# The b/a projection of a DeltaNet block: high and low weight halves in one stationary tile

## The chip, the cores and the metric

One core of a Trainium2 chip runs the whole block in one launch. The metric is device time in microseconds (us) of one execution, from the first to the last instruction of the program and the little that lies around it; where several runs are taken, the median counts. Engines are called by their short names: PE is the matrix engine TensorE, PEld its loading of the stationary operand, DVE is VectorE, ACT is ScalarE, POOL is GpSimd, and SP issues most of the transfers (DMA).

## The reference, cut to what matters

512 positions and 16 meta tokens in front of them (528 in all) go through one mixer layer of width 2048. One input projection `proj = xn @ w_in` feeds all branches; 32 of its 14,368 columns are b and a, one number for each position and head of the gated DeltaNet:

```python
proj = xn @ w_in
u_pool, z_pool, q, k, v, z_dn, b, a, gate_pool, gate_dn = jnp.split(proj, splits, axis=-1)
...
beta = jax.nn.sigmoid(b.astype(jnp.float32))
g = -jnp.exp(A_log) * jax.nn.softplus(a.astype(jnp.float32) + dt_bias)
...
gcum = jnp.cumsum(g, axis=-1)
```

From beta and the running sums of g come the decay factors that the eight pairs of heads use later. Everything is float32.

## The kernel before, in words

Activations and weights are float32, and a product is made of three products in the reduced type `float32r`: each operand is split into a high part (rounded to that type) and a low part (what the rounding left), and high x high, low x high and high x low are added in PSUM. The transposed activations lie in `xh` and `xl` (16 tiles of 128 rows, 528 columns); a weight tile in `wh` and `wl`.

PE works through the input projection in windows. Window (cp, j) of `window` (L520) takes column pair cp of the weights, one of two halves of 128 columns and one of two halves of the 16 row tiles: eight row tiles by three products by one product of 512 columns or two of 264 or 258. A hook after every second row tile slips other work in between: the pooling branch, the delta rule of the pair of heads before (`delta`), and, in the first two column pairs only, the small steps that turn b and a into a table (`table_steps`, L571). PE runs these strictly in the order in which they are written. ACT makes `wh` (L859), DVE makes `wl` (L1210), two windows ahead of PE; SP loads the raw weights (L440) and is held back by DVE's progress only.

The b/a projection sits at the end of window (0, 1). Its weights `wba` (2048 x 32) are loaded by SP (L431), with a matrix of constants `sums` behind it (L432). POOL fills two tiles `wbh` and `wbl` (16 row tiles of 128 columns each) with zeros (L1711, L1712). DVE copies the rounded weights into columns 0 to 15 (even heads) and 32 to 47 (odd heads) of `wbh` (L1269) and the rest into the same columns of `wbl` (L1273). PE then runs 16 row tiles by three products by two halves of 264 positions into two PSUM banks `pg` (through the helper at L518). DVE copies 48 rows of the result to `ba` (L1281). At the start of window (0, 3) PE turns `ba` round in five transposes, so that positions lie on the partitions (L583 for the four chunks of 128 positions, L584 for the meta tokens), and DVE and ACT make the table from that.

Around the change the order is this, all on PE: window (0, 1), b/a projection, window (0, 2), window (0, 3) with the transposes in it, window (1, 0) and so on.

Of the kernel before, what the change touches and what calls it, by code (L numbers as in the profile page):

```python
# [26 lines left out]
F32 = mybir.dt.float32  # L27
F32R = mybir.dt.float32r
ALU = mybir.AluOpType
# [3 lines left out]
P = 128  # L33
D = 2048
SEQ = 512
META = 16
T = SEQ + META
HALF = T // 2
QHALF = (SEQ + 4) // 2
KT = D // P  # L40
# [10 lines left out]
NCH = SEQ // C  # L51
# [24 lines left out]
CI = 0  # L76
# [1 line left out]
CEPS = CUP + C  # L78
NCONST = CEPS + 1
CU, CONES = NCONST, NCONST + P  # L80
CLEV = CONES + P
CZERO = CLEV + 2 * LOWC
NZERO = -(-NBLK * BROW // P)
NCOLS = CZERO + NZERO
# [10 lines left out]
def constants():  # L95

    import numpy as np

    c = np.zeros((P, NCOLS), np.float32)
    c[:, CI:CI + P] = np.eye(P)  # L100
    s = np.arange(P)
    c[:, CUP:CUP + C] = np.where(s[:, None] <= s[None], 0.0, NEG)
    c[:, CU:CU + P] = s[:, None] <= s[None]
    c[:, CONES:CONES + P] = 1.0
    for i, size in enumerate((BS, 2 * BS)):
        even = s.reshape(-1, 2, size)[:, 0].reshape(-1)
        c[:, CLEV + LOWC * i:CLEV + LOWC * (i + 1)] = s[:, None] // size == even[None] // size + 1
    c[:, CEPS] = EPS
    return c
# [9 lines left out]
def build(nc, x, meta_tokens, norm_w, w_in, conv_w, A_log, dt_bias, pool_mix, pool_scale, dn_norm_w,  # L119
# [8 lines left out]
    with outer:  # L128
# [5 lines left out]
        def sem(name):  # L134
            return outer.enter_context(nc.semaphore(name))

        sb = tensors(outer)
        cst = sb("cst", [P, NCONST])
# [36 lines left out]
        def layout(number):  # L175
            made = Layout()
            made.stack_id = number
            return made

        lay = layout(0)  # L180
# [35 lines left out]
        xh = lay.tensor("xh", [KT, T], F32R)  # L216
        xl = lay.tensor("xl", [KT, T], F32R)
# [7 lines left out]
        lay = layout(1)  # L225
        prow = lay.tensor("prow", [2, P])
        al = lay.tensor("al", [2, HEADS])
        wba = lay.tensor("wba", [KT, 2 * HEADS])
        sums = lay.tensor("sums", [2, P])
        at_xt = lay.at  # L230
        xt = lay.tensor("xt", [5, D])
        fst = lay.tensor("fst", [4, 4, P])
# [4 lines left out]
        lay = layout(2)  # L237
        lay.skip_to(at_xt)
        ba = lay.tensor("ba", [T])
# [7 lines left out]
        szp = lay.tensor("szp", [2, SEQ])  # L247
        yps = lay.tensor("yps", [2, SEQ])
        lay.skip_to(at_square)
        wbh = lay.tensor("wbh", [KT, P], F32R)  # L250
        wbl = lay.tensor("wbl", [KT, P], F32R)
        assert lay.at <= WORK
        lay.close()

        lay = layout(3)
# [13 lines left out]
        lay = layout(4)  # L269
# [4 lines left out]
        lay = layout(5)  # L274
# [14 lines left out]
        pg = [outer.enter_context(nc.psum_tensor(f"pg{i}", [P, 512], F32)) for i in range(3)]  # L289
# [4 lines left out]
        cst_loaded, par_loaded, ba_loaded = sem("cst_loaded"), sem("par_loaded"), sem("ba_loaded")  # L294
# [9 lines left out]
        ba_zero, ba_hi, ba_lo, ba_mm, ba_row = sem("ba_zero"), sem("ba_hi"), sem("ba_lo"), sem("ba_mm"), sem("ba_row")  # L304
# [64 lines left out]
        def tokens(n):  # L369

            return slice(META + n * C, META + (n + 1) * C)
# [43 lines left out]
        def _(sp):  # L415
            sp.dma_start(cst[:, :], consts[:, 0:NCONST]).then_inc(cst_loaded, 16)
            for i in range(5):
                src = meta_tokens if i == 0 else x[0, (i - 1) * P:i * P, :]
                sp.dma_start(xt[0:TILE_ROWS[i], i, :], src).then_inc(xt_loaded[i], 16)
                if i == 1:  # L420

                    cv = conv_w[0].rearrange("t (n c) -> t n c", c=P)
                    n = NTILE_CONV
# [5 lines left out]
                    sp.dma_start(prow[ROW_PS:ROW_DN, 0, :], pool_scale[0].rearrange("(k p) -> k p", p=P)).then_inc(par_loaded, 16)  # L429
                    sp.dma_start(prow[ROW_DN:ROW_DN + 1, 0, :], dn_norm_w).then_inc(par_loaded, 16)  # L430
            sp.dma_start(wba[:, :, :], w_in[0, :, COL_BA:COL_GATE].rearrange("(k p) c -> p k c", p=P)).then_inc(ba_loaded, 16)  # L431
            sp.dma_start(sums[:, :, :], consts[:, CU:CU + 2 * P].rearrange("p (i c) -> p i c", i=2)).then_inc(ba_loaded, 16)  # L432
            sp.dma_start(al[:, 0, :], A_log.broadcast_to([P, HEADS])).then_inc(ba_loaded, 16)
            sp.dma_start(al[:, 1, :], dt_bias.broadcast_to([P, HEADS])).then_inc(ba_loaded, 16)

# [80 lines left out]
        def _(pe):  # L516
            def product(dst, lhs, rhs, start, stop):
                return pe.matmul(dst, lhs, rhs, start=start, stop=stop)  # L518
# [34 lines left out]
            for i in range(5):  # L553
                r = TILE_ROWS[i]
                pe.wait_ge(x_scaled, i + 1)
                for b in range(4):
                    n = 4 * i + b
                    if n >= 4:
                        pe.wait_ge(x_f, n - 3)
                    for k in range(4):  # L560
                        kt = 4 * b + k
                        mm = pe.transpose(banks[n % 4][:, k * P:k * P + r], xt[0:r, i, kt * P:(kt + 1) * P],
                                          cst[0:r, CI:CI + r])
# [5 lines left out]
            def table_steps(cp, j, q):  # L569

                if (cp, j, q) == (0, 1, 3):  # L571

                    pe.wait_ge(ba_lo, 2)
                    for kt in range(KT):
                        for w, xx, first, last in ((wbh, xh, True, False), (wbh, xl, False, False), (wbl, xh, False, True)):
                            for i in range(2):
                                mm = product(pg[i][:, 0:HALF], w[:, kt, :], xx[:, kt, i * HALF:(i + 1) * HALF],
                                             first and kt == 0, last and kt == KT - 1)
                    mm.then_inc(ba_mm, 1)
                if (cp, j, q) == (0, 3, 0):  # L580
                    pe.wait_ge(ba_row, 4)
                    for n in range(NCH):
                        mm = pe.transpose(pg[2][:, 48 * n:48 * (n + 1)], ba[0:48, tokens(n)], cst[0:48, CI:CI + 48])  # L583
                    mm = pe.transpose(pg[2][0:META, 48 * NCH:48 * (NCH + 1)], ba[0:48, 0:META], cst[0:48, CI:CI + 48])  # L584
                    mm.then_inc(ba_tr, 1)
                if (cp, j, q) == (1, 1, 0):
                    pe.wait_ge(tab_dve, 3)
                    g = tq[:, 5, :, :].rearrange("p a n -> p (a n)")
                    w = PAIRS * NSLOT
                    pe.wait_ge(ba_loaded, 64)  # L590
                    for i in range(2):
                        mm = product(pg[2][:, i * w:(i + 1) * w], sums[:, i, :], g, True, True)
                    mm.then_inc(tab_mm, 1)
                if (cp, j, q) == (1, 2, 0):
                    pe.wait_ge(tab_dve, 5)
                    w = PAIRS * NSLOT
                    pe.transpose(pg[2][0:w, 0:P], tq[:, 5, :, :].rearrange("p a n -> p (a n)"), ident).then_inc(gsum_tr, 1)
# [606 lines left out]
        def _(dve):  # L1204
            tt = dve.tensor_tensor
# [53 lines left out]
                split_lo(0, 0, 1, q)  # L1259

            dve.wait_ge(ba_loaded, 64)
            dve.wait_ge(ba_zero, 2)

            def parity(t, e):
                return t[:, :, 32 * e:32 * e + 16].rearrange("p k (b h) -> p k b h", b=2)

            for e in range(2):
                src = wba[:, :, :].rearrange("p k (b h e) -> p k b h e", b=2, e=2)[:, :, :, :, e]
                dve.tensor_copy(parity(wbh, e), src).then_inc(ba_hi, 1)  # L1269
            dve.wait_ge(ba_hi, 2)  # L1270
            for e in range(2):
                src = wba[:, :, :].rearrange("p k (b h e) -> p k b h e", b=2, e=2)[:, :, :, :, e]
                tt(parity(wbl, e), src, parity(wbh, e).bitcast(F32), ALU.subtract).then_inc(ba_lo, 1)  # L1273
            dve.memset(tb[:, :, :, SLOTS:], 0.0).then_inc(ba_row, 1)
            dve.memset(tq[:, 5, :, SLOTS:], 0.0).then_inc(ba_row, 1)

            def table_dves(z, j, q):
                if (z, j, q) == (0, 2, 0):
                    dve.wait_ge(ba_mm, 1)
                    for i in range(2):  # L1280
                        dve.tensor_copy(ba[0:48, i * HALF:(i + 1) * HALF], pg[i][0:48, 0:HALF]).then_inc(ba_row, 1)  # L1281
                if (z, j, q) == (0, 3, 0):
                    dve.wait_ge(ba_tr, 1)
                    dve.wait_ge(ba_row, 2)
                    for e in range(2):
                        rows = slice(32 * e, 32 * e + 16)
                        src = pg[2][:, 0:48 * NCH].rearrange("p (n r) -> p n r", r=48)[:, :, rows]
                        dve.tensor_copy(tb[:, :, :, NCH * e:NCH * (e + 1)].rearrange("p b a n -> p n (b a)"), src)
                        src = pg[2][0:META, 48 * NCH:48 * (NCH + 1)][:, rows]
# [20 lines left out]
                if (z, j, q) == (1, 1, 1):  # L1310
                    dve.wait_ge(tab_mm, 1)
                    w = PAIRS * NSLOT
                    sums = pg[2][:, 0:2 * w].rearrange("p (i a n) -> p i a n", i=2, a=PAIRS)
# [378 lines left out]
        def _(pool):  # L1692
# [10 lines left out]
            for i in range(5):  # L1703
                r, c0 = TILE_ROWS[i], TILE_COL[i]
                for b in range(3):
                    n = 4 * i + b
# [1 line left out]
                    pool.tensor_tensor(xl[:, 4 * b:4 * b + 4, c0:c0 + r], fst[:, n % 4, :, 0:r],  # L1708
                                       xh[:, 4 * b:4 * b + 4, c0:c0 + r].bitcast(F32), ALU.subtract).then_inc(x_lo, 1)
            pool.wait_ge(x_sq, 5)  # L1710
            pool.memset(wbh[:, :, :].bitcast(F32), 0.0).then_inc(ba_zero, 1)  # L1711
            pool.memset(wbl[:, :, :].bitcast(F32), 0.0).then_inc(ba_zero, 1)  # L1712
            pool.wait_ge(x_tr, 20)
            mix_load(0)
            branch_store(0)
# [11 lines left out]

            pool.dma_start(lvm[:, :, :], consts[:, CLEV:CZERO].rearrange("p (l c) -> p l c", l=2)).then_inc(masks_loaded, 16)
            for i in range(2):
# [60 lines left out]
```

## Time and profile before

| what | us |
|---|---|
| three runs | 2069.03, 2075.73, 2074.65 |
| their median | 2074.65 |
| the profiled execution, its own time | 2070.47 |
| its span, first to last instruction | 2068.9 |
| PE busy in the span | 2021.4 (98%) |
| PE's share of the chain that ended last | 93% |

The profile was taken in an execution of its own, 4.18 us below the median of the three runs. A busy PE in such a profile is a PE with a matmul in its pipeline; how fast the matmuls follow each other is read from their start times, not from the duration of one, since they overlap.

### The profile page before, as it was taken

The page shows a single profiled execution, that of the slowest core. Times are in us where ns is not written, and L with a number is a line of the kernel's source. Part 1 is how long each engine was busy: PE and PEld are TensorE (multiplying, and loading weights), DVE is VectorE, ACT ScalarE, POOL GpSimd, SP SyncE. Part 2 cuts the span into 40 slices and gives each one's busy share as a digit, 9 for nine tenths or more (in the row PEclk, how much of TensorE's full clock was granted, in tenths as well). Part 3 has the DMA queues.
Part 4 walks back from the last instruction along what each step waited for, and adds up shares of the span by engine and source line. Part 5 has one row for each costly group of instructions (what it writes and reads, how often), then busy time and mean ns, then how long its engine had stood idle before and what let it go on. Part 6 is the DMA issues. An engine that isn't in the chain of part 4 may idle for free.

```text
span 2068.9 us, 33700 instructions
## 1 busy us (share of the span) xinstructions
PE 2021.4 (98%) x12540; PEld 1806.5 (87%) x12540; DVE 922.9 (45%) x2325; ACT 738.9 (36%) x2211; POOL 90.6 (4%) x115
## 2 busy tenths in 40 slices
PE   5999999999999999999999999999999999999996
PEld 5888899999999999999999988888888888888885
DVE  6333344556455455545556454322223534344332
ACT  5422224235252433525335252423224322223333
POOL 4000000000000000000000000000000000000000
PEclk8999999999999999999999999999999999999998
DMA  6133332234133241332323233343345444345222
GB/s 222 43 106 110 114 126 90 68 103 117 41 114 85 83 116 53 104 92 95 97 83 100 78 111 87 113 134 115 106 134 206 138 132 132 120 143 204 87 76 81
DMA packets 229516, 225.55 MB, mean 109 GB/s; under 512 B 33681, under 2 KB 214890, under 8 KB 228746
## 3 DMA queue, kind: packets, MB, share of 16 engines
q1 hardware_dynamic: 167090, 180.10, 27.0%
q10 hardware_dynamic: 55944, 22.63, 4.4%
q0 software_dynamic: 6368, 21.14, 3.1%
q8 instruction: 91, 1.49, 0.3%
q14 instruction: 23, 0.19, 0.0%
HBM read 199.65 MB, written 25.30 MB: 109 GB/s over the span
## 4 chain that ended last, share of the span: by engine, by line
PE 93%; DMA 3%; DVE 1%; ACT 1%; issue 1%; ACTq 0%; POOL 0%; SPq 0%; DVEq 0%
PE pj L518 80%; PE pg L518 10%; DMA st<-inverse_scratch 3%; PE pt L518 2%; PE pt L665 1%; PE pg L761 0%; PE pg L818 0%; DVE fst L1235 0%; POOL xl L1708 0%; ACTq L996 0%; DMA prow<-in_dn_norm_w 0%; ACT wh L859 0%; DVE res L1688 0%; DVE xl L1241 0%; ACTq L995 0%
## 5 line engine op out<-in xcount | busy, mean ns | idle before, releaser
L518 PE MATMUL pj<-xh,wh 128*128 128x264 f32 (+2 forms) x2688 | 739.2, 329 | 3.0 <-DVE wl L1210 3.0
L518 PE MATMUL pj<-xl,wh 128*128 128x264 f32 (+2 forms) x2688 | 719.8, 322 | 0.0
L518 PE MATMUL pj<-xh,wl 128*128 128x264 f32 (+2 forms) x2688 | 718.2, 322 | 0.0
L1210 DVE TENSOR_TENSOR wl<-raw,wh 128x256 fp32r<-128x256 f32 x896 | 346.3, 424 | 609.6 <-ACT wh L859 607.8
L518 PEld LDWEIGHTS pj<-xh,wh 128*128 128x128 f32 x2688 | 448.3, 190 | 46.9 <-issue 3.6
L518 PEld LDWEIGHTS pj<-xh,wl 128*128 128x128 f32 x2688 | 448.4, 190 | 38.0
L518 PEld LDWEIGHTS pj<-xl,wh 128*128 128x128 f32 x2688 | 448.2, 189 | 37.5 <-issue 1.0
L859 ACT ACTIVATE wh<-raw 128x256 fp32r<-128x256 f32 x896 | 306.3, 407 | 63.0 <-issue 42.7
L859 ACT ACTIVATE wh<-rawb 128x256 fp32r<-128x256 f32 x288 | 97.8, 406 | 182.2 <-PE pj L518 181.2
L518 PE MATMUL pj<-yl,wh 128*128 128x512 f32 x384 | 149.5, 389 | 0.0
L518 PE MATMUL pj<-yh,wl 128*128 128x512 f32 x384 | 149.5, 389 | 0.0
L518 PE MATMUL pj<-yh,wh 128*128 128x512 f32 x384 | 149.5, 389 | 0.0
L1559 DVE TENSOR_TENSOR wl<-rawb,wh 128x256 fp32r<-128x256 f32 x192 | 69.6, 420 | 92.2 <-ACT wh L859 92.2
L1376 DVE SCALAR_TENSOR_TENSOR stg<-xin,convcur,stg 128x528 f32<-128x528 f32 x144 | 109.7, 762 | 0.2
L859 ACT ACTIVATE xin<-pj 128x528 f32<-128x528 f32 (+1 forms) x48 | 29.2, 608 | 203.0 <-PE pj L518 173.4
L518 PE MATMUL pj<-mh,wh 128*128 128x512 f32 x256 | 101.1, 395 | 0.0
L518 PE MATMUL pj<-mh,wl 128*128 128x512 f32 x256 | 99.9, 390 | 0.0
L518 PE MATMUL pj<-ml,wh 128*128 128x512 f32 x256 | 99.8, 390 | 0.0
L1055 ACT ACTIVATE stg<-pj 128x512 f32<-128x512 f32 x32 | 19.2, 598 | 194.9 <-PE pj L518 194.9
L518 PEld LDWEIGHTS pj<-yh,wh 128*128 128x128 f32 x384 | 72.1, 188 | 15.0
L518 PEld LDWEIGHTS pj<-yl,wh 128*128 128x128 f32 x384 | 72.1, 188 | 14.9
L518 PEld LDWEIGHTS pj<-yh,wl 128*128 128x128 f32 x384 | 72.1, 188 | 14.9
(210 smaller groups left out, 1719.5 us busy)
## 6 DMA issues: line engine op xcount, KB each, us to landing
raw<-in_w_in SPq DMA_DIRECT2D x112, 1024.0 KB, 6.3
rawb<-in_w_dn_out SPq DMA_DIRECT2D x16, 1024.0 KB, 6.1
rawb<-in_w_o SPq DMA_DIRECT2D x12, 1024.0 KB, 5.4
gates_scratch<-stg ACTq DMA_DIRECT2D x32, 256.0 KB, 2.1
rawb<-in_w_pool_out SPq DMA_DIRECT2D x8, 1024.0 KB, 5.5
gst<-gates_scratch POOLq DMA_DIRECT2D x32, 256.0 KB, 3.1
yraw<-branch_scratch SPq DMA_DIRECT2D x1, 5632.0 KB, 22.7
xt<-in_x SPq DMA_DIRECT2D x4, 1024.0 KB, 6.9
```

Source lines behind the costliest of these rows:

```text
L518: return pe.matmul(dst, lhs, rhs, start=start, stop=stop)
L665: mm = pe.transpose(pt[rows, i * P:(i + 1) * P], src, ident)
L859: return act.activation(dst, src, ACT.Copy)
L1055: act.activation(gates_sb[c], pj[c][:, 0, :], ACT.Sigmoid).then_inc(proj_evac, 1)
L1210: tt(wl[:, j, 2 * q:2 * q + 2, :], raw[:, 2 * par + h, 2 * q:2 * q + 2, c * P:(c + 1) * P], wh[:, j, 2 * q:2 * q + 2, :].bitcast(F32), ALU ...
L1376: dve.scalar_tensor_tensor(acc, xin[:, src_tap:src_tap + T], w, acc, ALU.mult, ALU.add).then_inc(conv_step, 1)
L1559: tt(bwl[:, u, 2 * q:2 * q + 2, :], rawb[:, u, 2 * q:2 * q + 2, c * P:(c + 1) * P], bwh[:, u, 2 * q:2 * q + 2, :].bitcast(F32), ALU.subtra ...
```

## The change

The two weight tiles become one tile `wb`, with the high part in columns 0 to 47 and the low part in columns 64 to 111. A product of `wb` with `xh` gives high x high in rows 0 to 47 and low x high in rows 64 to 111 at once; a second one with `xl` adds the products with the low part of the activations. There are two passes where there were three. The rows are then 112 instead of 48, and the high and the low ones have to be added. That is done where the transposes stood: a product with a constant matrix of ones and zeros (`CSEL`, 112 rows used, 48 columns), loaded as a third plane of `sums`, transposes and adds in one. Where the matmul instruction took its transposing form before, it is an ordinary float32 product now.

```diff
+    c[0:48, CSEL:CSEL + 48] = np.eye(48)
+    c[64:112, CSEL:CSEL + 48] = np.eye(48)
...
-        sums = lay.tensor("sums", [2, P])
+        sums = lay.tensor("sums", [3, P])
...
-        wbh = lay.tensor("wbh", [KT, P], F32R)
-        wbl = lay.tensor("wbl", [KT, P], F32R)
+        wb = lay.tensor("wb", [KT, P], F32R)
...
-            sp.dma_start(sums[:, :, :], consts[:, CU:CU + 2 * P].rearrange("p (i c) -> p i c", i=2)).then_inc(ba_loaded, 16)
+            sp.dma_start(sums[:, :, :], consts[:, CU:CU + 3 * P].rearrange("p (i c) -> p i c", i=3)).then_inc(ba_loaded, 16)
...
                     for kt in range(KT):
-                        for w, xx, first, last in ((wbh, xh, True, False), (wbh, xl, False, False), (wbl, xh, False, True)):
+                        for xx, first in ((xh, True), (xl, False)):
                             for i in range(2):
-                                mm = product(pg[i][:, 0:HALF], w[:, kt, :], xx[:, kt, i * HALF:(i + 1) * HALF],
-                                             first and kt == 0, last and kt == KT - 1)
+                                mm = product(pg[i][:, 0:HALF], wb[:, kt, :], xx[:, kt, i * HALF:(i + 1) * HALF],
+                                             first and kt == 0, not first and kt == KT - 1)
                     mm.then_inc(ba_mm, 1)
                 if (cp, j, q) == (0, 3, 0):
                     pe.wait_ge(ba_row, 4)
+                    pe.wait_ge(ba_loaded, 64)
+                    sel = sums[0:112, 2, 0:48]
                     for n in range(NCH):
-                        mm = pe.transpose(pg[2][:, 48 * n:48 * (n + 1)], ba[0:48, tokens(n)], cst[0:48, CI:CI + 48])
-                    mm = pe.transpose(pg[2][0:META, 48 * NCH:48 * (NCH + 1)], ba[0:48, 0:META], cst[0:48, CI:CI + 48])
+                        mm = product(pg[2][:, 48 * n:48 * (n + 1)], ba[0:112, tokens(n)], sel, True, True)
+                    mm = product(pg[2][0:META, 48 * NCH:48 * (NCH + 1)], ba[0:112, 0:META], sel, True, True)
                     mm.then_inc(ba_tr, 1)
...
-            dve.wait_ge(ba_zero, 2)
+            dve.wait_ge(ba_zero, 1)
...
-                dve.tensor_copy(parity(wbh, e), src).then_inc(ba_hi, 1)
+                dve.tensor_copy(parity(wb, e, 0), src).then_inc(ba_hi, 1)
...
-                tt(parity(wbl, e), src, parity(wbh, e).bitcast(F32), ALU.subtract).then_inc(ba_lo, 1)
+                tt(parity(wb, e, 1), src, parity(wb, e, 0).bitcast(F32), ALU.subtract).then_inc(ba_lo, 1)
...
-                        dve.tensor_copy(ba[0:48, i * HALF:(i + 1) * HALF], pg[i][0:48, 0:HALF]).then_inc(ba_row, 1)
+                        dve.tensor_copy(ba[0:112, i * HALF:(i + 1) * HALF], pg[i][0:112, 0:HALF]).then_inc(ba_row, 1)
...
-            pool.memset(wbh[:, :, :].bitcast(F32), 0.0).then_inc(ba_zero, 1)
-            pool.memset(wbl[:, :, :].bitcast(F32), 0.0).then_inc(ba_zero, 1)
+            pool.memset(wb[:, :, :].bitcast(F32), 0.0).then_inc(ba_zero, 1)
```

The program's order on PE where the b/a projection begins, before and after (`pj` is the PSUM of the windows, `pg` that of the smaller products; x2 is a product for each half of the positions):

```order
L518 MATMUL pj<-xh,wl 128x264 x2
L518 MATMUL pg<-xh,wbh 128x264 [waits ba_lo]
L518 MATMUL pg<-xh,wbh 128x264
L518 MATMUL pg<-xl,wbh 128x264 x2
L518 MATMUL pg<-xh,wbl 128x264 x2
```

```order
L520 MATMUL pj<-xh,wl 128x264 x2
L520 MATMUL pg<-xh,wb 128x264 [waits ba_lo]
L520 MATMUL pg<-xh,wb 128x264
L520 MATMUL pg<-xl,wb 128x264 x2
L520 MATMUL pg<-xh,wb 128x264 x2
L520 MATMUL pg<-xl,wb 128x264 x2
```

The third product of each row tile, the one with `wbl`, is gone; the wait in front stays where it was, and window (0, 2) follows after 64 products instead of 96.

The order on PE at the start of window (0, 3), after its first two row tiles, before and after (`cst` holds the identity, `sums` now holds the constant matrix):

```order
L518 MATMUL pj<-xh,wl 128x264 x2
L583 MATMUL pg<-cst,ba 128x48 [waits ba_row]
L583 MATMUL pg<-cst,ba 128x48 x3
L584 MATMUL pg<-cst,ba 16x48
L518 MATMUL pj<-xh,wh 128x264 x2
```

```order
L520 MATMUL pj<-xh,wl 128x264 x2
L520 MATMUL pg<-sums,ba 128x48 [waits ba_loaded,ba_row]
L520 MATMUL pg<-sums,ba 128x48 x3
L520 MATMUL pg<-sums,ba 16x48
L520 MATMUL pj<-xh,wh 128x264 x2
```

Five instructions stand in the place of five, with one more wait; nothing moves past them.

## Rows read from the trace of the kernel before

**Rows 1.** The page: busy time of each engine; the chain that ended last.
```profile
PE 2021.4 (98%) x12540; PEld 1806.5 (87%) x12540; DVE 922.9 (45%) x2325; ACT 738.9 (36%) x2211; POOL 90.6 (4%) x115
...
PE 93%; DMA 3%; DVE 1%; ACT 1%; issue 1%; ACTq 0%; POOL 0%; SPq 0%; DVEq 0%
```

**Rows 2.** Waits of PE: who waited for whom: us in total, times, longest.
```profile
PE pg L518 <- DMA st<-inverse_scratch: 7.9, 7, 1.6
...
PE pj L518 <- DVE wl L1210: 3.0, 1, 3.0
```

**Rows 3.** Timeline of PE, b/a projection: start, duration, engine, line, out<-in, count.
```profile
49.91 0.40 PE L518 MATMUL pg<-xh,wbh 128*128 128x264 f32 x2
50.15 0.40 PE L518 MATMUL pg<-xl,wbh 128*128 128x264 f32 x2
50.39 0.41 PE L518 MATMUL pg<-xh,wbl 128*128 128x264 f32 x2
...
61.64 0.40 PE L518 MATMUL pj<-xh,wh 128*128 128x264 f32 x2
```

**Rows 4.** Timeline of PE, the five transposes, and the start of window (1, 0).
```profile
68.72 0.40 PE L518 MATMUL pj<-xh,wl 128*128 128x264 f32 x2
69.05 0.45 PE L583 MATMUL pg<-cst,ba 48*128 48x48 f32 x4
69.34 0.20 PE L584 MATMUL pg<-cst,ba 48*16 48x48 f32 x1
69.48 0.51 PE L518 MATMUL pj<-xh,wh 128*128 128x264 f32 x2
...
73.96 0.40 PE L518 MATMUL pj<-xh,wh 128*128 128x512 f32 x1
```

**Rows 5.** Timeline of PE, float32 products of the first pair of heads.
```profile
348.54 1.25 PE L518 MATMUL pg<-kq 128*128 128x128 f32 x12
349.72 0.66 PE L665 MATMUL pt<-cst,kq 128*128 128x128 f32 x4
...
356.04 1.95 PE L518 MATMUL pg<-kq 128*128 128x128 f32 x16
357.75 0.48 PE L518 MATMUL pj<-xh,wh 128*128 128x264 f32 x2
```

**Rows 6.** Groups of PE by shape: count | busy us, mean ns of one.
```profile
L518 PE MATMUL pg<-pooled,mixcur 128*128 128x512 f32 x32 | 14.4, 592 | 0.0
```

**Rows 7.** Timeline of DVE after the b/a projection.
```profile
61.84 0.76 DVE L1281 COPY ba<-pg 48x264 f32<-48x264 f32 x2 [10.35 <-PE pg L518]
...
63.86 1.42 DVE L1210 TENSOR_TENSOR wl<-raw,wh 128x256 fp32r<-128x256 f32 x4
```

**Rows 8.** DMA issues of the first 110 us: count, size, us to landing.
```profile
raw<-in_w_in SPq DMA_DIRECT2D x10, 1024.0 KB, 7.4
...
sums<-in_consts SPq DMA_DIRECT2D x1, 128.0 KB, 10.2
```

**Rows 9.** Timelines of SP and ACT: first raw weights issued; first rounded.
```profile
16.72 7.08 SPq L440 DMA_DIRECT2D raw<-in_w_in  x4
...
31.09 1.32 ACT L859 ACTIVATE wh<-raw 128x256 fp32r<-128x256 f32 x4
```

**Rows 10.** Windows: PE, PEld, DVE, ACT, POOL busy (count); granted clock; DMA share, GB/s.
```profile
768.40:771.80 3.40, 3.40 (x19) 3.40 (x17) 0.93 (x2) 0.00 (x0) 0.00 (x0) 0.50 0.00 0
...
1021.00:1024.40 3.40, 3.40 (x18) 3.40 (x18) 1.03 (x2) 0.00 (x0) 0.00 (x0) 0.50 0.00 0
```

**Rows 11.** The chain: the same 16 products in four successive pairs of heads.
```profile
516.57 1.97 PE pg L518 x16
...
641.51 1.97 PE pg L518 x16
...
766.29 1.97 PE pg L518 x16
...
892.92 2.04 PE pg L518 x16
```

More of the change, by code:

```diff
@@ L80 @@
 CU, CONES = NCONST, NCONST + P
-CLEV = CONES + P
+CSEL = CONES + P
+CLEV = CSEL + P
 CZERO = CLEV + 2 * LOWC
@@ L1261, in _, with parity @@
             dve.wait_ge(ba_loaded, 64)
-            dve.wait_ge(ba_zero, 2)
-            def parity(t, e):
-                return t[:, :, 32 * e:32 * e + 16].rearrange("p k (b h) -> p k b h", b=2)
+            dve.wait_ge(ba_zero, 1)
+            def parity(t, e, low):
+                return t[:, :, 64 * low + 32 * e:64 * low + 32 * e + 16].rearrange("p k (b h) -> p k b h", b=2)
             for e in range(2):
                 src = wba[:, :, :].rearrange("p k (b h e) -> p k b h e", b=2, e=2)[:, :, :, :, e]
-                dve.tensor_copy(parity(wbh, e), src).then_inc(ba_hi, 1)
+                dve.tensor_copy(parity(wb, e, 0), src).then_inc(ba_hi, 1)
             dve.wait_ge(ba_hi, 2)
```

## The prediction, written before the changed kernel ran

> **What bounds the kernel now.** I read the page first. PE has a matmul in flight for 98% of the span and 93% of the chain that ended last is PE [rows 1]; the 45% of DVE and 36% of ACT are averages and say only that neither is the bound as a whole. Since a busy PE can still be a waiting PE, the waits of PE came next: after its start-up it waits for DVE's low halves once, 3.0 us, and for the inverse blocks that come back by DMA, 7.9 us in seven waits of some 1 us, one for each pair of heads [rows 2]. The once is the wait ahead of window (0, 0); none lies at the b/a projection or near it. So in this stretch PE does nothing but issue, and what it is spared there should come off the end, unless something behind it was just in time. The timeline of PE gives the rate: products start in pairs every 0.24 us, without a gap, from the first product of the b/a projection at 49.91 to the first of window (0, 2) at 61.64 [rows 3].
>
> **What is removed.** 16 row tiles x 3 products x 2 halves are 96 products, and they take 61.64 - 49.91 = 11.73 us [rows 3], 0.1222 us each. The change keeps 64 of the same shape (128 rows in, 128 columns of weights, 264 positions) and drops 32: 32 x 0.1222 = 3.91 us less on PE. What a product costs does not depend on which of its 128 columns hold zeros: before, 96 of them did, and the products of the windows, all of whose columns are used, run at the same pace ahead of 49.91 and behind 61.64. So the two passes cost what two of three do now.
>
> The Trainium skill ("TensorE: Matmul & The Clock Gate", Back-to-back issue gap) gives a lone product of N columns N/2.4 + 2.5 ns, which for 264 columns would be an estimated 112.5 ns, and says that a real stream with its weight loads has another spacing. Rows 3 have 122 ns, so the measured spacing decides; by the page's formula the removal would be worth 3.60 us and the sum of this forecast -3.0 instead of -3.3.
>
> **What is added on PE.** Five transposes become five ordinary float32 products with the same `ba` as the stationary operand, 112 rows deep instead of 48. Today the five start at 69.05 and the windows go on at 69.48: 0.43 us [rows 4]. The trace shows that a float32 product leaves two matmul records: sixteen such records with 128 columns are the eight products of `kq` with `kq`, from 356.04 to 357.75, 1.71 us or 0.107 us a record; and of the twelve between 348.54 and 349.72 eight at 0.107 leave 0.32 us for the four of the meta tokens, 0.08 each [rows 5]. The four token products then take 8 x 0.107 = 0.86 us and the meta product 2 x 0.08 = 0.16, together 1.02 instead of 0.43: +0.59 us. I take these rows because the stationary operand is as wide in them (128 columns, and 16 for the meta tokens), while the moving operand is not longer here (48 columns). The ends: not below 0, since ten records replace five and nothing gets shorter; and at most as dear as the slowest float32 record of the trace, that of 512 columns with 14.4/32 = 0.45 us [rows 6], ten of which would be 4.5 us, +4.1.
>
> A rule of the skill speaks against the change here: "FP8 and Floating Point Precision" (TensorE Precision Notes) says that true FP32 takes four passes through the array. Rows 5 and 6 show two records a product and cannot show passes; by the rule four passes of 48 columns at 2.4 GHz would be an estimated 80 ns a product against 20 for one pass, +0.3 us for five, and the sum -3.6.
>
> **What is added and taken elsewhere, at nothing.** DVE's two copies of the result carry 112 rows instead of 48. They end at 62.60 (61.84 + 0.76) [rows 7], and PE wants them at 69.05 [rows 4]: 6.4 us of cover, in which even a copy that grew with its rows (0.76 x 112/48 = 1.77) has room. The change moves both ends alike, PE by window (0, 2) and DVE by the end of the projection. POOL fills one tile instead of two and DVE splits the weights somewhat earlier; PE found them ready at 49.91, so earlier brings nothing. The constant matrix adds 64 KB to `sums`, which was 128 KB [rows 8]. Behind it in SP's queue stand the first raw weights, issued from 16.72 on; with their 7.4 us to landing they are there at about 24.1, and ACT first rounds some at 31.09 [rows 8, 9]: 7 us of cover. The 128 KB landed 10.2 us after their issue with all that was queued ahead of them, so half as much more costs 5.1 us at the very most; without the cover window (0, 0) would start that much later. The new wait of PE for `ba_loaded` is for loads that DVE has waited for before it split the weights that PE has already used; behind it on PE is only window (0, 3).
>
> **What is late next.** PE reaches window (1, 0) at 73.96 [rows 4], 3.9 us less or so in the new kernel. Its low halves are among those that DVE makes from 63.86 to 65.28 [rows 7], right behind the copies of the result, so these move up with PE as well; 8.7 us of slack remain as they are. After that DVE and ACT go at PE's pace, since their buffers come free when PE or DVE is done with them, and the loads follow DVE.
>
> **Sum.** -3.91 + 0.59 = -3.32 us. The profiled execution would become 2070.47 - 3.32 = 2067.15. That execution lies 4.18 us below the median of the three runs, 2074.65; the four executions shown have a mean of 2072.48. The next step says where such a spread can come from, and I take the mean as what an execution of before costs: 2072.48 - 3.32 = 2069.2 us, which is 0.26% below the median shown.
>
> **The spread, and the rival on the other side.** In the profiled execution the granted clock of PE is 0.50 (1.2 of 2.4 GHz) in three stretches of 3.4 us in the phase of the head pairs, the first at 768.40, the last at 1021.00 [rows 10]; ahead of the first PE had sat idle for about 1 us in a wait for inverse blocks. Pairs without one are 641.51 - 516.57 = 124.94 us apart, the pair with the first is 892.92 - 766.29 = 126.63 long [rows 11]: 1.69 us for each. The same wait comes in every pair, but only some are followed by a drop. If an execution of the changed kernel meets it in all eight pairs, five more than the profile, it costs 5 x 1.69 = 8.45 and the time is 2070.47 - 3.32 + 8.45 = 2075.6: slower than the median of before by 1 us, in spite of the spared products. It decides from two more drops than before on (3.32/1.69). For it: the runs of before differ by 6.7 us, four drops' worth. Against it: nothing in the change touches the pairs, so more in all runs of one kernel would be chance; and even all eight do not reach 0.3%. The same mechanism on the near side, no drop at all, gives 2070.47 - 5.07 - 3.32 = 2062.1.
>
> **Other rivals.** Feeders late: PE comes 3.3 us earlier into windows (1, 0) to (1, 3) and waits there for low halves, so the gain is given back: 2072.5. For it: DVE waits for ACT over most of the stretch, and ACT makes the table from the result in the same place. Against: 8.7 us of slack at the first of these windows, and the table's work starts from PE's own products. Selection dear: the five products cost the upper end, +4.1 - 3.91 = +0.2, 2072.7; against it, only products with ten times the columns are that slow. In both the change does on PE what it says and the time stays.
>
> **How the numbers follow.** The forecast has 0.80; more drops than any run of before 0.06; no drops 0.03; feeders late 0.07; selection dear 0.04. A difference of 0.3%, 6.2 us, is about what a measurement of this kernel can tell from no change. In the forecast's case the time falls with the drops between 2069.03 - 3.32 = 2065.7 and 2075.73 - 3.32 = 2072.4; below 2068.4, where faster begins, lies 0.26 of the 0.80, and the rest is within. With no drops that makes 0.29 faster; the late feeders, dear products and more drops all end within 0.3%, and I leave 0.02 of them for slower. The range goes from 2064.5, under the lowest of the forecast's case, to 2075.5, where the rivals end.
>
> **What would show it.** Right: 64 products of the projection in 7.8 us (64 x 0.1222); ten records of the selection in about 1.0 us; window (1, 0) about 3.3 us earlier than 73.96; no new wait of PE for DVE or ACT before 140 us; pairs without a drop still 124.9 us apart. Wrong: products with `wb` more than 0.13 us apart; a selection of more than 1.5 us; PE idle at window (0, 2), (0, 3) or (1, 2); a start of window (0, 0) behind 35.5; or a pair that became longer at a granted clock of 1.00.

## The result and the profile after

The changed kernel takes 2060.68 us (median of six runs, 2058.57 to 2064.64), the kernel before on the same occasions 2070.9 us (median of six). The ratio is 0.9948, with a 95% interval from 0.9933 to 0.9964: 10 us less, three times the forecast sum and below the stated range, with the right sign. The profiled execution took 2059.99 us, its span 2058.4, 10.5 less than before.

Where it went is read from the same views. The page of the changed kernel (first part and chain), against [rows 1]:

```profile
PE 2015.6 (98%) x12513; PEld 1799.4 (87%) x12513; DVE 929.3 (45%) x2325; ACT 739.9 (36%) x2211; POOL 89.3 (4%) x114
...
PE 94%; DMA 2%; ACT 1%; DVE 1%; issue 0%; ACTq 0%; POOL 0%; DVEq 0%; SPq 0%
```

PE has 27 matmul records fewer, 32 gone and five more, as it should, and DMA's share of the chain fell from 3% to 2%. That second number is the clue. The waits of PE (us in total, times, longest), against [rows 2]:

```profile
PE pg L520 <- DMA st<-inverse_scratch: 4.1, 7, 0.9
PE pj L520 <- DVE wl L1214: 3.0, 1, 3.0
```

The one wait that the change does not touch, that for the inverse blocks in the pairs of heads, has half its size.

The timeline of PE at the projection and the selection (start, duration, engine, line, out<-in, count), against [rows 3, 4]:

```profile
49.46 0.41 PE L520 MATMUL pg<-xh,wb 128*128 128x264 f32 x2
49.71 0.40 PE L520 MATMUL pg<-xl,wb 128*128 128x264 f32 x2
...
57.27 0.40 PE L520 MATMUL pj<-xh,wh 128*128 128x264 f32 x2
...
64.59 1.18 PE L520 MATMUL pg<-sums,ba 112*128 112x48 f32 x10
65.70 0.51 PE L520 MATMUL pj<-xh,wh 128*128 128x264 f32 x2
...
70.19 0.39 PE L520 MATMUL pj<-xh,wh 128*128 128x512 f32 x1
```

The projection takes 57.27 - 49.46 = 7.81 us instead of 11.73, -3.92. The selection takes 65.70 - 64.59 = 1.11 instead of 0.43, +0.68, in ten records. Window (1, 0) starts at 70.19 instead of 73.96: -3.77, of which 0.45 was there ahead of the projection. Up to here the forecast holds. The other 6.7 us are behind it. The chain shows the first sixteen products of four successive pairs (start, duration, count), the second to fifth, as in [rows 11]:

```profile
512.00 1.97 PE pg L520 x16
...
635.98 1.97 PE pg L520 x16
...
760.69 1.97 PE pg L520 x16
...
884.59 1.97 PE pg L520 x16
```

They are 123.98, 124.71 and 123.90 us apart, where a pair without a drop of the clock took 124.94 before. And windows of the same trace (columns as in [rows 10]):

```profile
900.70:904.10 3.40, 3.40 (x19) 3.40 (x17) 1.91 (x5) 0.00 (x0) 0.00 (x0) 0.50 0.00 0
387.30:512.00 124.70, 123.96 (x956) 118.31 (x957) 69.14 (x175) 49.25 (x152) 5.15 (x6) 1.00 0.31 91
512.00:636.00 124.00, 123.81 (x957) 118.38 (x957) 67.39 (x175) 49.18 (x152) 5.56 (x6) 1.00 0.31 92
```

The stretch at 900.70 is the only one at a granted clock of 0.50 in the phase of the pairs; before there were three. Those three began 1.1 to 2.1 us behind the first product of a pair that had waited; this one begins 16.1 us behind the first product of the fifth pair, which had not waited, and right behind 32 short products (64 and 32 columns) without an idle PE. So the drops behind a wait went from three to none, and one of another kind came up. Waits shorter by 7.9 - 4.1 = 3.8 us and two drops fewer at 1.69 make 7.2, which is the missing 6.7 and a little. So the question was why a wait for a DMA in the middle of the kernel, with the same bytes, got shorter.

### The profile page after: what moved, and what is told of

Same layout as the page of the kernel before. It is cut to its first block, busy times and chain, and to the rows that moved or that the text cites. A ratio compares the mean times of both kernels' runs of the same rounds, so it can differ in the third digit from the quotient of the medians.

```text
span 2058.4 us, 33646 instructions
## 1 busy us (share of the span) xinstructions
PE 2015.6 (98%) x12513; PEld 1799.4 (87%) x12513; DVE 929.3 (45%) x2325; ACT 739.9 (36%) x2211; POOL 89.3 (4%) x114
## 4 chain that ended last, share of the span: by engine, by line
PE 94%; DMA 2%; ACT 1%; DVE 1%; issue 0%; ACTq 0%; POOL 0%; DVEq 0%; SPq 0%
PE pj L520 81%; PE pg L520 10%; DMA st<-inverse_scratch 2%; PE pt L520 2%; PE pt L669 1%; PE pg L765 0%; PE pg L822 0%; POOL xl L1712 0%; DVE fst L1239 0%; ACTq L1000 0%; ACT xsquare L896 0%; ACT wh L863 0%; DVE res L1692 0%; DMA xt<-in_meta_tokens 0%; PE pj L564 0%
## 5 line engine op out<-in xcount | busy, mean ns | idle before, releaser
L1214 DVE TENSOR_TENSOR wl<-raw,wh 128x256 fp32r<-128x256 f32 x896 | 351.7, 431 | 606.9 <-ACT wh L863 604.7
L1014 ACT ACTIVATE oo<-pt,cur 128x128 f32<-128x128 f32 x64 | 20.1, 365 | 181.9 <-PE pt L520 181.9
```

Of the source, the lines that this page charges most:

```text
L1014: act.activation(oo[:, at, :], pt[:, h * HD:(h + 1) * HD], ACT.Copy, scale=cur[:, EG, at:at + 1]).then_inc(o_inter, 1)
L1214: tt(wl[:, j, 2 * q:2 * q + 2, :], raw[:, 2 * par + h, 2 * q:2 * q + 2, c * P:(c + 1) * P], wh[:, j, 2 * q:2 * q + 2, :].bitcast(F32), ALU ...
```

## The experiments

Three theories were set against each other. A: PE, 3.8 us earlier, meets loads and clock better in the pairs. B: the wider constants move what lies in device memory, and the loads are faster. C: PE's shorter program is cut at other places into the blocks in which it is fetched, and a block no longer comes in among the inverse blocks (the heads' inverse matrices, stored to device memory and loaded back by ACT's queue). Chance was the fourth. Theory C was formed after the first four runs.

**b_ctrl**, no edit. 

> The kernel before, unchanged, for a trace from the same chip as the next three. If the 6.4 us that the changed kernel gained in the phase of the head pairs (beyond the 3.8 us up to window (1, 0)) were chance of one execution or a difference between chips, this trace has PE's waits for inverse blocks anywhere between 4 and 8 us in sum and its raw loads landing after 5.6 us as in the changed kernel. If the gain belongs to the kernels, it has again some 8 us of these waits and a median of 6.3 us for the raw loads, at 2069 to 2076 us.

One execution of 2073.18 us. PE waits 8.1 us for inverse blocks, and the raw loads land after 6.2 us (median). It is one execution, but with the first trace it says that the waits belong to the kernel and not to one execution or chip.

**a_again**, no edit of the changed kernel. 

> The changed kernel again, beside the others on one chip: ratio 0.995 as before (2059 to 2065 us) if its gain belongs to the kernel; nearer to 0.998 if half of it was the chip or chance.

2060.85 us, ratio 0.9958 (0.9943 to 0.9973): the gain belongs to the kernel as well. The profiled execution, at 2055.9 us the fastest of its four, has waits of 3.1 us and no drop, where the first trace of the same kernel had one: the number of drops varies between executions.

**b_pad**, theory B alone. 

> The kernel before with the matrix of constants 128 columns wider, as in the changed kernel, the new columns loaded by nobody. Theory A: no change, ratio 0.999 to 1.001, raw loads at 6.3 us. Theory B: -6 to -7 us, ratio 0.997, raw loads at 5.6 us and PE's waits for inverse blocks at about 4 us.

```diff
-CLEV = CONES + P
+CSEL = CONES + P
+CLEV = CSEL + P
```

2070.76 us, ratio 1.0001 (0.9990 to 1.0012), and the wait is as it was:

```profile
PE pg L519 <- DMA st<-inverse_scratch: 7.8, 7, 1.7
```

Theory B falls. (The wider matrix is not loaded in this run, so it shows the layout to be free, not the load.)

**b_2pass**, the removal alone. 

> The kernel before without the third product of the b/a projection (high x with the low weights is left out, so b and a are less exact); everything else as it was, the layout and the constants too. Theory A (PE coming earlier to everything behind the projection is enough, and the pairs fall better against loads and clock): 2060 us, ratio 0.9945 to 0.996, PE's waits for inverse blocks at about 4 us in sum. Theory B (the loads got faster because the wider constants move what lies in device memory): only the 32 products, -3.9 us, ratio 0.998, waits at 8 us.

```diff
-for w, xx, first, last in ((wbh, xh, True, False), (wbh, xl, False, False), (wbl, xh, False, True)):
+for w, xx, first, last in ((wbh, xh, True, False), (wbh, xl, False, True)):
```

2056.26 us, ratio 0.9930 (0.9917 to 0.9942), even below what A had foreseen:

```profile
PE pg L518 <- DMA st<-inverse_scratch: 2.0, 5, 0.9
```

32 products fewer give 14 us, ten more than they take. That fits A, but also C: 32 products are 64 instructions, a load of the weights and a product each. It is also 4.4 us below the changed kernel, of which the selection accounts for 0.68 and shorter waits (2.0 against 4.1) for 2.1; why they are shorter, no run shows.

What speaks for C is in the DMA view of a short window. In the kernel before, the three us ahead of the first product of the third pair (at 641.51) have one packet of the kind "instruction" (queue and kind: packets, MB, share of 16 engines):

```profile
q10 hardware_dynamic: 430, 0.19, 26.3%
q8 instruction: 1, 0.02, 2.4%
```

It is 16 KB in one piece, 2.4% of 16 engines for 3 us, that is about 1.15 us on one engine, and it starts 2.55 us ahead of the product. In the changed kernel the window ahead of the same product (633 to 635.97) has none:

```profile
q10 hardware_dynamic: 830, 0.39, 54.1%
```

Its block came at 620.2, 15.8 us ahead, in the window from 619 to 622, where nothing else is moved:

```profile
q8 instruction: 1, 0.02, 2.5%
```

and the next one 0.9 us behind the product. It is like this in the first seven pairs of both kernels: one block 2.5 us ahead, or blocks at about -16 and +1. The Trainium skill ("Runtime: NRT & Kernel Launch", Terms) says that the program memory of an engine is refilled in blocks of 16 KiB, and (What's in a NEFF) that an instruction has 64 B, which makes 256 to a block; the packets of this trace agree in size.

There are eight pairs, and the eighth turns it round. Before, it is the one pair without a wait, and its block comes 15.3 us ahead of the product; in the changed kernel a block comes 9.2 us ahead, and PE waits 0.89 us, the longest wait of that trace. The chain there (start, duration), before and after:

```profile
1268.98 0.11 issue
1269.09 1.97 PE pg L518 x16
```

```profile
1251.91 6.54 DMA st<-inverse_scratch
1258.45 0.14 issue
1258.59 1.97 PE pg L520 x16
```

So it is in every trace of the runs that follow: a block 8 to 9 us ahead of the eighth pair goes with a wait there, a block 15 us or more ahead with none. The eighth pair has other transfers around it than the rest, but PE comes to it 10.5 us earlier after the change and waits longer, which Theory A would not have.

The loads that PE waits for are three for each pair. Their lines in the list of DMA issues (count, size, median us to landing), before and after:

```profile
st<-inverse_scratch ACTq DMA_DIRECT2D x8, 512.0 KB, 7.1
...
st<-inverse_scratch ACTq DMA_DIRECT2D x8, 2.0 KB, 7.8
```

```profile
st<-inverse_scratch ACTq DMA_DIRECT2D x8, 512.0 KB, 7.1
st<-inverse_scratch ACTq DMA_DIRECT2D x8, 2.0 KB, 7.1
```

The big load is unchanged; the smallest, issued last and last to land, is 0.7 us faster. The next runs shift PE's program with instructions that only count up an unused semaphore, ahead of PE's first product:

```diff
+            for _ in range(53):
+                pe.sem_inc(pe_gate, 1)
             pe.wait_ge(cst_loaded, 16)
```

**a_p53**, the changed kernel with PE's program as long as before. 

> The changed kernel with 53 instructions that do nothing but count up an unused semaphore, at the head of PE's program, where PE waits for its first data. They take back the 53 instructions by which the change shortened PE's program ahead of the loop over the head pairs (64 for 32 products, less 10 for the five products and 1 for the wait). Theory C (where PE's program is cut into the 16 KB blocks that it is fetched in decides: in the kernel before a block comes in 2.5 us ahead of the first product of each pair, among the inverse blocks): the fetch is back at -2.5 us, the waits at about 8 us in sum, and the time at 2070 - 3.3 to 3.8, 2066.5 us, ratio 0.998. Theory A (PE being earlier): no change against the changed kernel, 2060 us, ratio 0.995 to 0.996.

2065.85 us, ratio 0.9982 (0.9968 to 0.9996). PE's first product is at 9.27 us (9.38 before) and the first pair at 387.05 (387.32 in the changed kernel), so nothing is delayed at the start. The block is back, in the window from 633.9 to 636.9, ahead of the product at 636.89, and so is the wait:

```profile
q10 hardware_dynamic: 365, 0.16, 21.8%
q8 instruction: 1, 0.02, 2.4%
```

```profile
PE pg L520 <- DMA st<-inverse_scratch: 8.0, 7, 1.5
```

Theory A falls: PE is as early at the pairs as in the changed kernel. What is left of the gain, 0.18%, is 3.7 us, about the sum of the forecast, though the interval (0.04% to 0.32%) is wide. The trace comes from an execution of 2072.29 us, one of the slowest three of the twelve; a drop of 13.7 us stands in it, behind the wait of the sixth pair.

**b_p192**, the kernel before with the cut of b_2pass. 

> The kernel before with 192 such instructions where PE is idle at the start (102 at the head, 45 ahead of each of the last two row tiles of x). 256 instructions of 64 B are 16 KB, so 192 more cut the blocks at the same places as the 64 fewer of the kernel with two products. Theory C: no fetch between -15 and 0 us, waits of about 2 us in sum, 2060 to 2064 us, ratio 0.995 to 0.997, though no product is saved. Theory A: 2070 us, ratio 0.9995 to 1.001.

2071.07 us, ratio 1.0011 (0.9999 to 1.0023): as a time, a miss. The trace says why. The timeline of PE (the first product, and the first of window (0, 0)), the waits, and the DMA from 651 to 653:

```profile
16.79 0.43 PE L552 MATMUL pt<-cst,prow 121*128 121x121 f32 x1 [16.79 <-issue]
...
44.90 0.81 PE L518 MATMUL pj<-xh,wh 128*128 128x264 f32 x2 [1.85 <-DVE wl L1214]
```

```profile
PE pg L518 <- DMA st<-inverse_scratch: 2.5, 4, 1.4
```

```profile
q8 instruction: 1, 0.02, 4.4%
```

The filling was not hidden: 102 instructions held PE's first product until 16.79 (64 of them, in the next run, until 10.96: 0.15 us for each of the 38 between), and window (0, 0) began 9.4 us late, at 44.90 instead of 35.50. The block of the third pair comes behind its product at 650.30, the waits are 2.5 us, and the span ends 0.8 us later than before (2069.7 against 2068.9). Of the 9.4 us 0.9 were gone by the first pair (400.01 against 391.52), and 7.7 more by the eighth (1269.85 against 1269.09). Theory C is borne out in the waits and in the time of the pairs, and its price for the filling was wrong.

**b_p64**, a third cut. 

> The kernel before with 64 such instructions at the head. Theory C: the fetch moves to about -6.4 us, still within the time in which the inverse blocks and the raw weights come in, so the waits stay near 1 us a pair or grow a little: ratio 0.999 to 1.002. Were it only the last 2.5 us that hurt, it would be as fast as 2062 to 2064 us. Theory A: 2070 us.

2072.21 us, ratio 1.0011 (0.9994 to 1.0027), and PE's first product at 10.96, window (0, 0) 1.4 us late (36.92). The block now comes in from 634 to 637, 6.7 us ahead of the product at 643.63, while a raw load is under way:

```profile
q1 hardware_dynamic: 1056, 1.07, 108.0%
q8 instruction: 1, 0.02, 2.4%
```

```profile
PE pg L518 <- DMA st<-inverse_scratch: 7.1, 7, 1.2
```

So the place need not be the last 2.5 us; at 6 to 7 us ahead, among the loads, it costs nearly as much. The raw loads land after 5.7 us here (median), as fast as after the change (5.6, against 6.3 before), and the waits are still 7.1: the faster raw loads are not what shortened the waits.

**a_p245**, the changed kernel with the cut of b_2pass. 

> The changed kernel with 245 such instructions in PE's idle time at the start (137 at the head, 54 ahead of each of the last two row tiles of x): the blocks are cut as in the kernel with two products, 11 instructions from where the changed kernel has them. Theory C: 2056 to 2060 us, ratio 0.993 to 0.995, at or a little below the changed kernel. Theory A: 2060 us, ratio 0.995 to 0.996.

2076.86 us, ratio 1.0029 (1.0019 to 1.0039): the filling costs too much here as well (PE's first product at 22.12, window (0, 0) at 53.36, 18.1 us later than in the changed kernel, where it is 35.29). Waits of 3.5 us and one drop are much as in the changed kernel. It says nothing about the 11 instructions.

If the last small load is what decides, it can be issued first.

```diff
+                    act.dma_start(tail(st), blocks(inv_d[0], NBLK - 2, NBLK).rearrange("a j c -> j a c")).then_inc(inv_loaded, 16)
                     act.dma_start(slots(tm), full_rows(inv_d[1])).then_inc(inv_loaded, 16)
                     act.dma_start(slots(st), full_rows(inv_d[0])).then_inc(inv_loaded, 16)
-                    act.dma_start(tail(st), blocks(inv_d[0], NBLK - 2, NBLK).rearrange("a j c -> j a c")).then_inc(inv_loaded, 16)
```

**b_tail**, this in the kernel before. 

> The kernel before, only that ACT issues the smallest of the three loads of inverse blocks (2 KB, the meta tokens') first instead of last. Theory C1 (the block of instructions that comes in 2.5 us ahead of the first product delays just this last small load, which lands 0.23 us ahead of the product; the two big ones land 1.7 us ahead at the latest): the waits fall from 8 us to under 2 in sum, the drops of the clock behind them go, 2057 to 2062 us, ratio 0.994 to 0.996. Theory C2 (the block takes its share of the DMA engines from whichever load is last): the waits stay at 6 us or more, ratio 0.998 to 1.001.

2058.39 us, ratio 0.9943 (0.9925 to 0.9961): as much as the change's whole gain, without the change. ACT's issues of the third pair before (start, duration of the issue, line, out<-in), and in b_tail:

```profile
632.23 0.39 ACTq L995 DMA_DIRECT2D tm<-inverse_scratch  x1
632.65 0.85 ACTq L996 DMA_DIRECT2D st<-inverse_scratch  x1
633.52 2.99 ACTq L997 DMA_DIRECT2D st<-inverse_scratch  x1
```

```profile
628.79 0.31 ACTq L995 DMA_DIRECT2D st<-inverse_scratch  x1
629.13 0.69 ACTq L996 DMA_DIRECT2D tm<-inverse_scratch  x1
629.85 0.60 ACTq L997 DMA_DIRECT2D st<-inverse_scratch  x1
```

```profile
PE pg L518 <- DMA st<-inverse_scratch: 0.9, 3, 0.3
```

Issuing the last small load took ACT 2.99 us behind the big ones, and ahead of them 0.31. The block of instructions still comes ahead of the product (1.9 us in the third pair), but 0.9 us of waits are left. The one drop left, at 653.36, is of the kind that follows no wait. Of the two theories C1 holds. That the block alone delays the small load is not shown, since the changed kernel, whose first seven pairs have no block there, still had 3.2 us of waits in them with this load last.

**a_tail**, the same in the changed kernel. 

> The changed kernel with the same exchange of the loads. Theory C1: its 4.1 us of waits and most drops go too, 2054 to 2057 us, ratio 0.992 to 0.993. Theory C2: 2059 to 2061 us, as the changed kernel.

2055.47 us, ratio 0.9924 (0.9906 to 0.9942), no drop of the clock in the pairs:

```profile
PE pg L520 <- DMA st<-inverse_scratch: 1.5, 4, 0.7
```

This is the lowest median of all, and against b_tail it gives the price of the change with most of the coupling taken out: 2055.47 - 2058.39 = -2.9 us by the medians of six (-3.8 by the means; the highest time of a_tail, 2057.94, lies just under the lowest of b_tail, 2058.03).

**a_tail9**, and all three loads a step earlier (`if m == W0 + 9` instead of `W0 + 10`). 

> As the run before, and ACT issues all three loads one step (two row tiles of PE, 1.5 us) earlier. By both theories no wait for inverse blocks is left, the pairs are about 123.5 us apart without a drop, 2053 to 2056 us, ratio 0.992 to 0.993; were the time lost elsewhere, it would stay at 2060 us.

2055.75 us, ratio 0.9923 (0.9905 to 0.9941):

```profile
PE pg L520 <- DMA st<-inverse_scratch: 1.7, 4, 0.6
```

The time is in the range, but that of a_tail; the waits did not go. The two big loads took 7.8 and 9.0 us to landing (median) instead of 5.7 and 6.9, the small one 4.5 as before: issued 1.5 us earlier, the big ones landed no sooner. That they stand behind the raw weights is likely, but no run shows it.

Together, from the profiled execution of each kernel, with the median of all its executions (block: place of the 16 KB packet against the first product of the first seven pairs; drops: stretches at 0.50 in the pairs, those that begin within 2.5 us of the first product of a pair that waited, and others; b_ctrl's second and a_p53's fourth lasted 13.7 us, the rest 3.4):

| kernel | PE instructions ahead of the pairs | block, us | waits, us | drops behind a wait | others | median, us |
|---|---|---|---|---|---|---|
| before | 0 | -2.5 | 7.9 | 3 | 0 | 2070.9 |
| b_ctrl | 0 | -2.5 | 8.1 | 2 | 0 | 2073.18 (one run) |
| b_pad | 0 | -2.5 | 7.8 | 3 | 0 | 2070.76 |
| a_p53 | 0 | -2.5 | 8.0 | 4 | 0 | 2065.85 |
| b_p64 | +64 | -6.2 to -6.9 | 7.1 | 5 | 1 | 2072.21 (1.4 late) |
| after | -53 | -16, +1.1 | 4.1 | 0 | 1 | 2060.68 |
| a_again | -53 | -16, +1.1 | 3.1 | 0 | 0 | 2060.85 |
| b_2pass | -64 | -15.8, +1.1 | 2.0 | 0 | 1 | 2056.26 |
| b_p192 | +192 | -15.5, +1.1 | 2.5 | 0 | 1 | 2071.07 (9.4 late) |
| a_p245 | +192 | -15.9, +1.1 | 3.5 | 1 | 0 | 2076.86 (18 late) |
| b_tail | 0 | -1.2 to -1.9 | 0.9 | 0 | 1 | 2058.39 |
| a_tail | -53 | -15.5, +1.0 | 1.5 | 0 | 0 | 2055.47 |
| a_tail9 | -53 | -15.7, +1.0 | 1.7 | 0 | 1 | 2055.75 |

## Why the prediction was wrong, step by step

- **What is removed** was right: -3.92 us against -3.91.
- **What is added on PE** was right in kind and 0.09 us short: +0.68 against +0.59. By the estimates from the Trainium skill, four passes ("FP8 and Floating Point Precision", TensorE Precision Notes) would have made it +0.3, and the spacing of a lone product ("TensorE: Matmul & The Clock Gate", Back-to-back issue gap) the removal 3.60; both are further from the trace.
- **What is taken elsewhere, at nothing**: held for the engines and loads that it names. No wait of PE for DVE or ACT came up, and window (0, 0), ahead of which the wider constants are loaded, began at 35.29 instead of 35.50. It leaves out what the change takes from PE's own program.
- **What is late next** held for the windows; the late feeders and the dear selection did not come.
- **The sum**, -3.32, is about what the change is worth by itself: PE measured -3.92 + 0.68 = -3.24, a_p53 has -3.7 (0.9982), a_tail against b_tail -2.9.
- **The spread** is the step that failed: "nothing in the change touches the pairs, so more in all runs of one kernel would be chance". I saw a wait of some 1 us for inverse blocks and a drop of the clock behind some of them, and priced a drop at 1.69 us; but I took its frequency for chance and the wait of 1 us for fixed. I also put down seven waits as one for each pair and as coming "in every pair": there are eight pairs, and the one without a wait was the one without a block near it. The waits, and the drops behind them, hang on where PE's program is cut: 53 instructions fewer move a block out of the train of loads, the waits fall by 3.8 us and the drops from three to one. The sign that was named for this failed too: pairs without a drop came to 123.90 to 124.71 us apart, not 124.9. My "no drops" case, 2062.1, was given 0.03 and is the nearest to what was measured, but by luck: it takes three drops away and leaves the waits at 7.9. I counted what the removed products cost in PE's time, and not that they are also 64 instructions in a program that is read from memory while it runs.
- The base was a little high too: 2072.48 from four executions, where the kernel before, on the later occasions, has medians of 2069.2 to 2070.9.

Shown is that PE's program length alone brings the waits back (a_p53) or takes them away (b_p192), with the block where the count of instructions puts it, and that the order of the three loads alone takes them away as well (b_tail). Not settled is how the block holds up the loads, why one at -6.7 us hurts as much as one at -2.5 (b_p64), why a wait of 1 us is followed by a drop in some pairs and not in others, and why b_2pass is as far below the changed kernel as it is.

## What to carry to other kernels

Removing instructions ahead of a long unrolled loop (all its rounds stand in the program one behind the other) moved the points at which the loop's own code is fetched. If such a loop waits just in time for a small DMA, look in the DMA view for the packets of kind "instruction" near that wait before a few us of unexpected gain or loss are put down to the edit; the test is to fill the program up to its old length where the engine is idle anyway, with the 0.15 us for each filling instruction reckoned in. The remedy here was not the filling but the order of the loads: the smallest, waited for together with big ones, went first.

## What the runs showed that I had not expected

A block of instructions of 16 KB occupied one DMA engine for about 1.15 us, and one such block in seven pairs of heads was worth 4 to 6 us in waits over the kernel (7.9 or 8.0 against 4.1, 7.9 against 2.0 and 2.5), and some 3.4 us more in drops of the granted clock to 0.50 (two fewer at 1.69). A 2 KB load took 7.8 us to landing behind two of 512 KB and 5.0 ahead of them (b_tail). An instruction of PE that only counts up a semaphore took 0.15 us in a row of them (16.79 - 10.96 us for 38 more).
